# Interleaving the high/low split of the layer input with the eviction of its transposes

**Profiler page.** The page is one execution under the profiler, slowest core; times in us unless marked ns, Lnnn a source line. Parts: engine busy times, 40 slices in busy tenths (PEclk is TensorE's granted clock), DMA queues, the critical chain, the costliest instruction groups (busy, mean ns, idle before and its releaser), DMA issues. The chain is left out here.

```text
span 808.0 us, 10464 instructions
## 1 busy us (share of the span) xinstructions
PE 715.9 (89%) x3772; PEld 544.8 (67%) x3772; DVE 530.4 (66%) x799; ACT 404.5 (50%) x601; POOL 128.3 (16%) x168
## 2 busy tenths in 40 slices
PE   4999999899999989999987478999999999999800
PEld 1349999759898755555543467888888888888600
DVE  5355526476612056564544649999999999999548
ACT  1645333311223144564442238787787887878333
POOL 2000000000022047552220210112111111220000
PEclk9999999999999989999997579999999999999955
DMA  9991415230398191000004998999999999997073
GB/s 324 418 393 43 175 39 205 104 108 10 133 199 329 53 393 55 0 27 1 27 27 155 382 342 275 353 374 381 388 375 389 382 386 394 373 385 262 28 278 130
DMA packets 67260, 183.75 MB, mean 227 GB/s; under 512 B 4656, under 2 KB 4688, under 8 KB 63888
## 3 DMA queue, kind: packets, MB, share of 16 engines
q1 hardware_dynamic: 58144, 161.39, 53.8%
q0 software_dynamic: 7312, 19.61, 7.0%
q10 hardware_dynamic: 1760, 2.17, 0.9%
HBM read 175.26 MB, written 14.19 MB: 234 GB/s over the span
## 5 line engine op out<-in xcount | busy, mean ns | idle before, releaser
L1431 DVE TENSOR_TENSOR WL<-slot,WH 128x1024 fp32r<-128x1024 f32 x192 | 223.4, 1221 | 1.6 <-ACT WH L994 0.8
L994 ACT CAST WH<-slot 128x1024 fp32r<-128x1024 f32 x192 | 187.2, 1055 | 0.0
L1635 PE MATMUL bank<-WH,xgTh 128*128 128x512 f32 x256 | 102.7, 401 | 4.5 <-DVE WL L1431 3.0
L1635 PE MATMUL bank<-WL,xgTh 128*128 128x512 f32 x256 | 100.9, 394 | 0.0
L1635 PE MATMUL bank<-WH,xgTl 128*128 128x512 f32 x256 | 100.8, 394 | 0.0
L1635 PE MATMUL bank<-hTh,WP 128*128 128x384 f32 (+1 forms) x320 | 99.2, 310 | 0.6 <-DVE hTl L1141 0.6
L1635 PE MATMUL bank<-hTh,WL 128*128 128x384 f32 (+1 forms) x320 | 98.8, 309 | 0.0
L1635 PE MATMUL bank<-hTl,WP 128*128 128x384 f32 (+1 forms) x320 | 98.8, 309 | 0.0
L1537 PE MATMUL bank<-slot,big 128*128 128x512 f32 (+1 forms) x224 | 91.5, 558 | 1.6 <-issue 1.6
L1546 PE MATMUL bank<-ident,big 128*128 128x128 f32 x424 | 63.6, 291 | 14.2 <-DMA big<-h_scratch,big 8.1
L476 DVE TENSOR_TENSOR WL<-slot,WP 128x1024 fp32r<-128x1024 f32 x24 | 29.4, 1242 | 63.0 <-ACT WP L470 62.4
(11 more groups left out here) (225 smaller groups left out, 1056.2 us busy)
## 6 DMA issues: line engine op xcount, KB each, us to landing
slot<-in_w_gate SPq DMA_DIRECT2D x16, 2048.0 KB, 13.8
slot<-in_w_up SPq DMA_DIRECT2D x16, 2048.0 KB, 16.2
slot<-in_w_down SPq DMA_DIRECT2D x16, 2048.0 KB, 15.1
slot<-in_w_ada SPq DMA_DIRECT2D x12, 2048.0 KB, 13.5
slot<-in_w_in SPq DMA_DIRECT2D x6, 2048.0 KB, 19.3
big<-y_scratch SPq DMA_DIRECT2D x5, 1024.0 KB, 9.0
big<-m_scratch POOLq DMA_DIRECT2D x8, 512.0 KB, 8.9
slot<-in_w_out SPq DMA_DIRECT2D x2, 2048.0 KB, 14.7
```

What stands on the lines that cost most here:

```text
L994: act.copy(WH[:, high_half(w, s), r, :], quarter(s, w, r)).then_inc(high_ok[w], 1)
L1431: dve.tensor_tensor(WL[ESLOT[3 * s + w]][:, r, :], quarter(s, w, r), WH[:, high_half(w, s), r, :].bitcast(F32), ALU.subtract).then_inc(low ...
L1635: ins = pe.matmul(out, l[u], r[v], start=first and i == 0, stop=last and i == 2)
```

**Starting point.**

| | us |
|---|---|
| median of 3 runs (lowest, highest) | 809.47 (808.62, 809.69) |
| the profiled execution, its own time | 809.69 |
| the profiled execution, its span in the trace | 808.0 |
| TensorE (PE) busy | 715.9 (89%) |
| VectorE (DVE) busy | 530.4 (66%) |
| ScalarE (ACT) busy | 404.5 (50%) |
| GpSimd (POOL) busy | 128.3 (16%) |

**Computes.**

```python
def trunk_layer(x, cond, lp, attend):
    sh1, sc1, gt1, sh2, sc2, gt2 = ada_mod(cond, lp['w_ada'], lp['b_ada'])
    h = rms_norm(x, lp['norm1_g']) * (1.0 + sc1) + sh1
    q, k, v, hy = split_projection(h @ lp['w_in'])
    att = attend(q, k, v)
    hyo = hyena_mixer(hy, lp)
    merged = jnp.concatenate([rms_norm(att, lp['gnorm_att']), rms_norm(hyo, lp['gnorm_hyena'])], axis=-1)
    x = x + gt1 * (merged @ lp['w_out'])
    h2 = rms_norm(x, lp['norm2_g']) * (1.0 + sc2) + sh2
    x = x + gt2 * hier_moe(h2, lp)
    return x, k, v
```

**Patch.** The high copies of the latent tiles and two casts of weight quarters move on ScalarE into the loop that empties the transposes, ahead of the emptying of the context bank. On VectorE the low parts of the input and of the weight move likewise into the loop over its transposes, ahead of its context bank. No instruction is added or removed.

```diff
@@ scalar engine
                 b = full(act, "xT", k)
                 drain(act.activation(hT[:, k, 0:LAT], b[:, :], ACT.Identity, scale=mcol[:, 0, k, 0:1],
                                      bias=mcol[:, 1, k, 0:1]), "xT", k)
+                for j in (k - 1, k):
+                    have(act, "xT", j)
+                    act.copy(hTh[:, j, 0:LAT], hT[:, j, 0:LAT]).then_inc(hTh_ok, 1)
+                if 1 < k < 6:
+                    win_high(act, 0, k // 2 + 1)
             b = full(act, "xTp", 1)
...
             drain(ins, "xTp", 1)
-            for k in range(KT):
-                have(act, "xT", k)
-                act.copy(hTh[:, k, 0:LAT], hT[:, k, 0:LAT]).then_inc(hTh_ok, 1)
-                if k in (1, 3):
-                    win_high(act, 0, 2 + k // 2)
             for g in range(2):
@@ vector engine
                 drain(dve.tensor_scalar(hT[:, k, 0:LAT], b[:, :], mcol[:, 0, k, 0:1], mcol[:, 1, k, 0:1],
                                         ALU.mult, ALU.add), "xT", k)
-                if k == 2:
-                    win_low(dve, 0, 0)
+                if k > 1:
+                    input_low(k - 2)
+                    input_low(k - 1)
+                    win_low(dve, 0, k // 2 - 1)
             b = full(dve, "xTp", 0)
...
             drain(ins, "xTp", 0)
-            for r in range(4):
-                if r:
-                    win_low(dve, 0, r)
-                input_low(2 * r)
-                input_low(2 * r + 1)
+            input_low(KT - 2)
+            input_low(KT - 1)
+            win_low(dve, 0, 3)
             input_low(KT)
```

**Predicted.** TensorE was taken to set the pace around this stage, so the first projection's start counts: 809.5 us before + 6.1 later start + 0.8 low clock = 816.4 us, range 814.8 to 818.2.

**After the run.** The edit cost 0.75% of the run time.

| | us |
|---|---|
| median after, 8 runs (lowest, highest) | 812.87 (811.61, 817.36) |
| median before, 8 runs (lowest, highest) | 808.16 (804.39, 809.87) |
| ratio after to before, 95% interval | 1.0075 (1.0048 to 1.0101) |
| the profiled execution after, its own time and its span | 813.81, 812.1 |

The change makes the kernel slower by some 0.75%, little but clear of the noise: 0.0075 x 808.16 = 6.1 us by the ratio (3.9 to 8.2), 4.7 us by the medians. Busy times hardly move (TensorE 715.9 to 714.6 us, VectorE 530.4 to 530.1, ScalarE 404.5 to 404.2), as the same instructions run in another order.

The account below looks back on a forecast made before the run.

Parts of the forecast that it names:

- The cause: First projection opens four banks; the last two, holding context transposes, are emptied behind moved work, free near 66.4 and 66.0 us.
- the earlier low parts gain nothing: After the first projection starts, TensorE did not wait for low parts, so having them earlier saves no time.
- no idle time takes the delay up: Stages after the first projection hang on TensorE's results, so no slack was expected to take up the delay.
- The rival: Idle time at 420 to 460 us, bounded by transfers not waiting for this stage, swallows all delay: 809.5 us; same 0.03.
- the sum: Whole kernel: 809.5 us before, plus 6.1 for the late start and 0.8 for the clock, gives 816.4 us.
- The base: Time of the whole kernel before the change, taken as 809.5 us.
- The lateness of the start: First projection starts at about 66.9 us instead of 60.84, 6.1 us late.
- the sum of five such durations: Work moved ahead of VectorE's context bank: 3 x 1.28 us of low parts plus 2 x 1.22 of weight quarters, 6.3 us.
- the 0.3 us in which VectorE was to wait for ScalarE: Ahead of the first projection, VectorE waits some 0.3 us for ScalarE, bringing the start to about 66.9 us.
- The step from the bank to the start: Context banks free near 66.4 and 66.0 us, then first projection at about 66.9, including some 0.3 us of VectorE waiting.
- The clock: Low TensorE clock after some 5 us standing still before the first projection: a third of 2.3 us, 0.8 us.
- What comes back later: Stages after the first projection: no slack expected to take the delay up, and no term for it in the forecast.

**Why the prediction was right in direction and wrong in size.**

**The cause was right.** It said that the first projection opens four banks, two of which still hold the context transposes, and that the change puts other work ahead of emptying these. That is the main cause of the slowdown: in the changed kernel TensorE stood still for 4.78 us until VectorE had emptied its context bank. With nothing else altered than two spare banks in place of those two, the wait was 1.32 us and the kernel took 810.1 us, against 812.87 for the change and 809.03 for the kernel before (ratio to before 1.0007, 0.9984 to 1.0031). The projection still started 1.9 us later than before the change, since the last latent banks are emptied later too. The Trainium skill, Perfetto Trace Analysis, section Matmuls, says that independent matmul groups should rotate through different PSUM banks, so that ScalarE or VectorE empties one while the next group computes. The trace agrees: with two other banks the start came 3.46 us earlier (12.93 to 9.47 us after the first transpose).

**That the earlier low parts gain nothing was right, and so was that no idle time takes the delay up.** TensorE had not waited for low parts behind the start. The rival, that the idle time from 420 to 460 us swallows the delay, did not come: the two long waits there are 2.92 and 5.26 us before and after, and the one behind them, at the first rows of the experts, is 8.12 us before and 7.92 us after, all only later. But the prediction took this to mean that the whole delay reaches the end, and that missed: some 2 us came back, most of it by the clock, below.

**The time was wrong: 816.4 us, range 814.8 to 818.2, against 812.87.** The step that failed is the sum, a base of 809.5 us, a start 6.1 us later and 0.8 us for the low clock behind it, with nothing for what the later stages give back. The largest miss is that last term, 1.7 and 2.3 us in the two traces of the changed kernel.

- The base was the median of three runs, 809.47 us, taken as exact. Over eight runs the kernel before has 808.16, and single runs lie between 804.39 and 809.87. That is 1.3 of the 3.5 us missed (in 19 other runs the median was 809.03, so this much is in part chance), and a range of 3.4 us was narrower than the spread of the base alone.
- The lateness of the start was put at 6.1 us and is 5.40. VectorE's context eviction came 5.9 us later in its chain, not 6.6: an instruction starts some 0.08 us before the row of the one ahead of it ends (two low parts begin at 55.48 and take 1.29 us, the next begins at 56.69), so the sum of five such durations is 0.4 us too long; and the 0.3 us in which VectorE was to wait for ScalarE did not occur. The step from the bank to the start was right: before, the projection started 0.75 us behind VectorE's bank, with the first low part, and after the change 0.21 us behind it, so the start is late by less than the bank.
- The clock was given 0.8 us, a third of an estimate of 2.3, and no row showed that a third was right. Behind the wait of 4.78 us it cost 1.35 us in the first trace of the changed kernel and 2.2 us in the second.
- What comes back later was put at nothing, and was 1.7 and 2.3 us between the spectrum of the context tokens and the experts, most of it by the clock. In the first trace the clock did not fall behind the wait for that spectrum, and the way from there to the attention took 130.38 us instead of 131.86. In the second this way was 1.5 us longer, and the attention behind it 3.3 us shorter than before.

So the first trace gives 5.4 + 1.4 - 1.7 = 5.1 us and the second 5.4 + 2.2 - 2.3 = 5.3, beside 4.7 us by the medians; the ratio, 6.1 us with 3.9 to 8.2, holds both this and the 6.9 us forecast. Why the clock gives back that much later stays open: of eight traces, of all the kernels run, the five in which it had fallen at the first projection show 0.3 to 2.3 us, and the three in which it had not show none, but no kernel altered the clock alone.

**What to carry to other kernels.**

When work is moved ahead of an eviction, look for who opens that bank next: a producer that opens several banks before its first product starts with the last of them, however early its other operands are. Interleave ahead of the evictions only what the consumer waits for, or give it banks that are free. And where the clock of TensorE moves, take the base and the range from the spread of several runs, not from one trace.

**What the runs showed of the hardware.**

- TensorE's granted clock fell behind waits of 2.98 to 4.78 us ahead of the first projection in all five traces that have one (products 0.32 us apart instead of 0.17), and not behind the 1.32 us wait with two spare banks for that projection. Behind the 2.59 us wait for the spectrum of the context tokens, the same in every trace, it fell in some traces and not in others, of the same kernel too. The Trainium skill, Perfetto Trace Analysis, section Matmul Optimizations, says that this engine's power follows its utilization, so that matmuls should run back to back. The waits at the first projection agree; the 2.59 us wait shows that the length of a wait alone does not decide.
- The order of waits and instructions repeats almost exactly, 12.93 us twice with the change and 7.53 and 7.52 us before it from the first latent transpose to the first projection, while single runs of the kernel before differ by 6.3 us (804.13 to 810.38). The clock does not repeat so: behind the same wait of 4.78 us it cost 1.35 us in one trace of the changed kernel and 2.2 us in the other. How much of the spread of the runs that makes was not shown.
- Where a product waits for several semaphores, the engine that the trace names need not be the one that ended the wait. With only ScalarE's half of the change kept, the trace named a low part of VectorE for a wait of 4.26 us ahead of the first projection. The program waits there for the first low part alone, and that was done over 4 us before the start; the last to come was ScalarE's eviction of its context bank, over 0.37 us before it.
